# Differential attention heads: the halo queries score 256 keys on each of four column tiles, in one plain fp32 product

## The diff under test

Each of the four copies of the halo queries now scores only the 256 keys that its group of partitions will turn. That is one plain fp32 product per group, 128 rows by 32 columns of the array, moving 256 keys, from k_rows; it stands between the two token blocks of the first half of the values. As the low keys overwrite k_rows, DVE makes both halves of k_lo after these products. A softmax row is now spread over four groups of partitions: each group has its own maximum and sum; they are brought together by a product with a 0/1 matrix (`share_halo`) after the first half of the next head's keys, and ACT and DVE work out a weight for each group (`halo_weights`, `finish_halo`). The halo's rows on DVE and ACT are 256 elements wide and not 1,024, and one transpose replaces four. The two projection slots of the halo scores are gone, and the order after the last head is moved by one gate. The diff without its constants, semaphore names and the renumbering of waits:

```diff
--- before.py
+++ after.py
-GATES_EARLY = 4
+GATES_EARLY = 5
+HALO_GATE = 1
...
-        project(("h", h, 0))
-        project(("h", h, 1))
...
-                 ("qh_hi", [P, P], F32R), ("qh_lo", [P, P], F32R))
-        attn, raw, w_hi, w_lo, h_hi, h_lo, h_own, rstd_x, k_hi, k_lo, q_hi, q_lo, qh_hi, qh_lo = phase(*early)
+                 ("qh", [P, TURN_BLOCK]), ("sel", [P, P]), ("part_stats", [P, 28]))
+        attn, raw, w_hi, w_lo, h_hi, h_lo, h_own, rstd_x, k_hi, k_lo, q_hi, q_lo, qh, sel, part_stats = phase(*early)
+        part_mask, sign_mask, part_weights, part_scratch = (part_stats[:, at:at + PARTS] for at in (0, 4, 8, 12))
+        shared_in = part_stats[:, 16:24]
...
-        df_raw, df_raw_h, df_bias, df_bias_h = (view(at, S) for at in (6 * S, 7 * S, 8 * S, 6 * S))
+        df_raw, df_raw_h, df_bias = (view(at, S) for at in (6 * S, 7 * S, 8 * S))
         df_p = [view(at, S) for at in (2048, 3072)]
-        df_a, df_ph = view(10 * S, S), view(11 * S, S)
+        df_a = view(10 * S, S)
+        df_ph, df_bias_h = (view(at, S // PARTS) for at in (11 * S, 6 * S))
...
-        def by_part(queries):
-
-            return queries[:, :].rearrange("p (i c) -> p i c", i=PARTS)
+        halo_bank, shared_stats = ps[:, SC + 3, 0:S // PARTS], ps[:, SC + 2, 0:2 * PARTS]
 
         def halo_place(m):
 
             rows = slice(64 * m, 64 * m + 64)
-            return rows, (rows, slice(None), slice(HALO * m, HALO * m + HALO))
-
-        def halo_of(key, rows):
-
-            return ps[rows, FILL[key] % 2, 0:HALO].unsqueeze(1).to_broadcast([rows.stop - rows.start, PARTS, HALO])
...
-            def products3(out_ap, hi, lo, keys_at):
-
-                pe.matmul(out_ap, hi, k_hi[keys_at], start=True, stop=False)
-                pe.matmul(out_ap, hi, k_lo[keys_at], start=False, stop=False)
-                return pe.matmul(out_ap, lo, k_hi[keys_at], start=False, stop=True)
...
-                pe.wait_ge(df_turned, PARTS * (h + 1))
+                pe.wait_ge(df_turned, h + 1)
...
+            def share_halo(h):
+
+                pe.wait_ge(df_hstat, h + 1)
+                pe.matmul(shared_stats, sel[:, :], shared_in, start=True, stop=True).then_inc(df_s, 1)
...
+                    share_halo(h - 1)
...
-                def pair_values(i):
+                def pair_values(i, between=None):
...
+                        if between is not None and j == 0:
+                            between()
                     last.then_inc(pj_ready, 1)
 
-                pair_values(0)
-                if h:
-
-                    pe.wait_ge(df_max, 2 * h)
-
-                def halo_scores(i):
-                    key = ("h", h, i)
-                    wait_bank(key)
-                    products3(pj(key, HALF), qh_hi[:, :], qh_lo[:, :],
-                              (slice(None), slice(i * HALF, (i + 1) * HALF))).then_inc(pj_ready, 1)
-
+                def halo_scores():
+
+                    pe.wait_ge(pj_free, FILL["k", h, 1] + 1)
+                    if h:
+
+                        pe.wait_ge(df_max, 3 * h)
+                    keys = k_rows[:, 0:S].rearrange("p (b i) -> p b i", b=NB)
+                    for i in range(PARTS):
+                        part = slice(i * TURN_BLOCK, (i + 1) * TURN_BLOCK)
+                        last = pe.matmul(halo_bank[part], qh[:, :], keys[:, :, part], start=True, stop=True, skip_group_check=True)
+                    last.then_inc(df_s, 1)
+
+                pair_values(0, halo_scores)
 
                 pe.wait_ge(pj_free, FILL["q", h] + 1)
                 for i in range(2):
+                    if i:
+
+                        pe.wait_ge(df_max, 3 * h + 1)
 
                     pe.wait_ge(k_ready, KEYS_NO["k", h, i] + 1)
 
...
                                              start=(n_pass == 0), stop=(n_pass == 2))
                             if i and n_pass == 2:
                                 last.then_inc(df_s, 1)
-                    halo_scores(i)
...
-                if j < GATES_EARLY:
-                    if steps:
-                        steps.pop(0)()
+                if steps:
+                    steps.pop(0)()
+                if j == HALO_GATE:
+                    share_halo(DIFF_H - 1)
...
-            def take_keys(keys):
-
-                def low(key, at):
-                    dve.wait_ge(k_rounded, KEYS_NO[key] + 1)
-                    dve.tensor_tensor(k_lo[:, at], k_rows[:, at], k_hi[:, at].bitcast(F32), ALU.subtract).then_inc(k_ready, 1)
-
-                for i, (key, at, tokens) in enumerate(keys):
-                    take(key, k_rows[:, at], rstd_x[:, tokens])
-                    if i:
-                        low(*keys[i - 1][0:2])
-                low(*keys[-1][0:2])
+            def take_keys(h, i):
+                at = slice(i * HALF, (i + 1) * HALF)
+                take(("k", h, i), k_rows[:, at], rstd_x[:, at])
+
+            def low_keys(h, i):
+
+                at = slice(i * HALF, (i + 1) * HALF)
+                dve.wait_ge(df_s, 4 * h + 1)
+                dve.wait_ge(k_rounded, KEYS_NO["k", h, i] + 1)
+                dve.tensor_tensor(k_lo[:, at], k_rows[:, at], k_hi[:, at].bitcast(F32), ALU.subtract).then_inc(k_ready, 1)
...
+            by_row = idn[:, :].rearrange("p (j i) -> p j i", j=PARTS)
+            dve.tensor_reduce(part_mask, by_row, AX_X, ALU.add).then_inc(lam_ok, 1)
+            dve.tensor_reduce(sel[:, 0:TURN_BLOCK], idn[:, :].rearrange("p (j i) -> p i j", j=PARTS), AX_X, ALU.add).then_inc(lam_ok, 1)
+            dve.wait_ge(lam_ok, 5)
+            dve.tensor_scalar(sign_mask, part_mask, sign, None, ALU.mult)
+            dve.tensor_copy(sel[:, TURN_BLOCK:].rearrange("p (j i) -> p j i", i=TURN_BLOCK), over(sel[:, 0:TURN_BLOCK], PARTS - 1))
...
+            def finish_halo(h):
+
+                dve.wait_ge(df_s, 4 * h + 4)
+                dve.tensor_reduce(neg_all, shared_stats[:, 0:PARTS], AX_X, ALU.min).then_inc(df_neg, 1)
+                dve.wait_ge(df_exp, 4 * h + 4)
+                dve.tensor_tensor_reduce(part_scratch, part_weights, sign_mask, 1.0, 0.0, ALU.mult, ALU.add, own_weight)
+                dve.tensor_tensor_reduce(part_stats[:, 24:28], part_weights, shared_stats[:, PARTS:2 * PARTS], 1.0, 0.0, ALU.mult, ALU.add,
+                                         den_all).then_inc(df_coef, 1)
+                dve.wait_ge(df_coef, 2 * h + 2)
+                dve.reciprocal(rdh, den_all).then_inc(df_rec, 1)
+                dve.wait_ge(df_rec, 2 * h + 2)
+                dve.tensor_scalar(df_ph, df_ph, rdh, own_weight, ALU.mult, ALU.mult).then_inc(df_halo, 1)
+
             def turn_halo(h):
 
                 dve.wait_ge(df_halo, h + 1)
                 if h:
 
                     dve.wait_ge(tb_full, TURN["o", h - 1] + 1)
-                for i in range(PARTS):
-                    part = slice(i * TURN_BLOCK, (i + 1) * TURN_BLOCK)
-                    dve.transpose(df_aT[part, :, OWN:], df_ph[part].rearrange("p (b q) -> p b q", b=NB)[:, :, part]).then_inc(df_turned, 1)
+                dve.transpose(df_aT[:, :, OWN:], df_ph.rearrange("p (b q) -> p b q", b=NB)).then_inc(df_turned, 1)
...
+                    for i in range(PARTS):
+                        part = slice(i * TURN_BLOCK, (i + 1) * TURN_BLOCK)
+                        last = dve.tensor_scalar(df_bias_h[part].rearrange("p (r c i) -> p r c i", r=4, c=2),
+                                                 by_block(df_raw_h[part, i * S // PARTS:(i + 1) * S // PARTS]), 0.5, None, ALU.mult)
+                    last.then_inc(diff_table, 1)
+
+                take_keys(h, 0)
...
+                    finish_halo(h - 1)
...
-                for m in range(2):
-                    rows, at = halo_place(m)
-                    dve.scalar_tensor_tensor(by_part(qh_lo)[at], halo_of(key, rows), DIFF_SCALE, by_part(qh_hi)[at].bitcast(F32),
-                                             ALU.mult, ALU.subtract)
...
-                take_keys([(("k", h, 1), slice(HALF, S), slice(HALF, S))])
+                take_keys(h, 1)
                 next_slope()
+                for i in range(2):
+                    low_keys(h, i)
+                dve.wait_ge(diff_table, 2 * h + 2)
+                dve.tensor_tensor_reduce(df_ph, halo_bank, df_bias_h, 1.0, -3e38, ALU.add, ALU.max, mxh).then_inc(df_max, 1)
                 take_values(h, 0)
-                dve.wait_ge(diff_table, 2 * h + 2)
-
-                def halo_max(i):
-                    key = ("h", h, i)
-                    at = slice(i * HALF, (i + 1) * HALF)
-                    dve.wait_ge(pj_ready, FILL[key] + 1)
-                    dve.tensor_tensor_reduce(df_ph[:, at], pj(key, HALF), df_bias_h[:, at], 1.0, -3e38, ALU.add, ALU.max,
-                                             mxh[:, i:i + 1]).then_inc(pj_free, 1)
-
-                halo_max(0)
+
                 for m in range(2):
-                    dve.wait_ge(df_s, 2 * h + m + 1)
+                    dve.wait_ge(df_s, 4 * h + m + 2)
```

(96 more changed lines are left out.)

## The program it belongs to

```python
def diff_attention(q, k, v, lam, sub_g, lam_init):   # 8 heads, two 64-wide maps per head
...
        s = jnp.einsum('bhcqe,bhcke->bhcqk', qb, kh).astype(jnp.float32) * scale
        s = s - slopes[:, None, None, None] * dist.astype(jnp.float32)
        s = jnp.where(dist >= 0, s, NEG)
        p = jax.nn.softmax(s, axis=-1)
        a = p[:, :, 0] - lam * p[:, :, 1]
        return jnp.einsum('bhqk,bhke->bhqe', a.astype(vh.dtype), vh)
```

## The kernel as it stood

| | |
|---|---|
| time, median of 3 runs | 720.88 us (717.46 to 775.45) |
| the profiled execution: its time / span of the slowest core (core 5) | 718.73 us / 716.9 us |
| spans of the eight cores | 709.4 to 716.9 us |
| mean granted PE clock of core 5 | 0.982 |
| busy: PE, PEld | 691.0 us (96%), 642.2 us (90%) |
| busy: DVE, ACT, POOL | 332.8 us (46%), 198.5 us (28%), 167.0 us (23%) |
| share of PE in the chain that ended last | 90% |
| window 270 to 450 us (differential heads): PE, DVE, ACT, POOL busy | 180.00, 90.80, 41.42, 41.20 us |

### Its profile

The page is one execution under the profiler, slowest core; times in us unless marked ns, Lnnn a source line. Parts: engine busy times, 40 slices in busy tenths (PEclk is TensorE's granted clock), DMA queues, the critical chain, the costliest instruction groups (busy, mean ns, idle before and its releaser), DMA issues.

```text
span 716.9 us, 12224 instructions; the slowest of 8 cores (709.4 to 716.9 us)
## 1 busy us (share of the span) xinstructions
PE 691.0 (96%) x5093; PEld 642.2 (90%) x5093; DVE 332.8 (46%) x735; ACT 198.5 (28%) x429; POOL 167.0 (23%) x111
## 2 busy tenths in 40 slices
PE   5999978999899999999999999999999999999996
PEld 4999978999799988888888898899999889999995
DVE  0872312235556343555545454462222322767775
ACT  4872103341520021213221131222102013443442
POOL 0312400604500430430070060000100003544542
PEclk9998998999999999999999999999999979999999
DMA  8995699404528541072130102106899939899960
GB/s 235 326 316 170 211 289 270 184 2 107 160 59 263 188 137 59 0 235 74 45 118 1 59 24 94 31 20 202 270 324 318 333 127 287 273 308 315 320 225 29
DMA packets 44133, 125.65 MB, mean 175 GB/s; under 512 B 4144, under 2 KB 15280, under 8 KB 43568
## 3 DMA queue, kind: packets, MB, share of 16 engines
q1 hardware_dynamic: 41280, 116.49, 52.7%
q10 hardware_dynamic: 2800, 8.39, 3.1%
HBM read 118.05 MB, written 6.82 MB: 174 GB/s over the span
## 4 chain that ended last, share of the span: by engine, by line
PE 90%; DVE 3%; DMA 3%; ACT 2%; issue 1%; POOL 0%; SPq 0%; DVEq 0%; POOLq 0%; ACTq 0%
PE ps L1235 18%; PE ps L818 8%; PE ps L919 4%; PE ps L907 4%; PE ps L906 4%; PE ps L908 4%; PE ps L802 4%; PE ps L800 4%; PE ps L801 4%; PE ps L863 4%; PE ps L984 3%; PE ps L1046 3%; PE ps L832 3%; PE ps L1063 2%; PE ps L1084 2%; PE ps L1179 2%
## 5 line engine op out<-in xcount | busy, mean ns | idle before, releaser
L1235 PEld LDWEIGHTS ps<-xg,tail_raw 128*128 128x128 f32 x832 | 96.3, 190 | 1.4
L1235 PE MATMUL ps<-xg,tail_raw 128*128 128x130 f32 x832 | 97.2, 275 | 0.0
L688 POOL TENSOR_SCALAR w_hi<-raw 128x1024 fp32r<-128x1024 f32 x22 | 25.9, 1176 | 215.3 <-PE ps L908 121.3
L906 PE MATMUL ps<-w_hi,h_hi 128*128 128x256 f32 x256 | 72.7, 284 | 0.0
L907 PE MATMUL ps<-w_lo,h_hi 128*128 128x256 f32 x256 | 72.4, 283 | 0.0
L908 PE MATMUL ps<-w_hi,h_lo 128*128 128x256 f32 x256 | 72.4, 283 | 0.0
L818 PE MATMUL ps<-h_own,raw 128*128 128x130 f32 x576 | 68.2, 275 | 1.2 <-DVE qp_lo L1478 1.0
L818 PEld LDWEIGHTS ps<-h_own,raw 128*128 128x128 f32 x576 | 66.6, 190 | 2.6 <-issue 2.1
L771 POOL TENSOR_TENSOR d_lo<-tail_raw,d_hi 128x1024 fp32r<-128x1024 f32 x22 | 53.0, 2410 | 48.2 <-ACT d_hi L2140 48.2
L690 POOL TENSOR_TENSOR w_lo<-raw,w_hi 128x1024 fp32r<-128x1024 f32 x24 | 60.0, 2501 | 10.0 <-ACT w_hi L1857 8.2
L1802 DVE TENSOR_TENSOR mm<-cv,ab 128x128 f32<-128x128 f32 x22 | 48.6, 2208 | 25.2 <-ACT cv L2133 25.2
(11 more groups left out here) (276 smaller groups left out, 1371.2 us busy)
## 6 DMA issues: line engine op xcount, KB each, us to landing
tail_raw<-w_stream SPq DMA_DIRECT2D x102, 512.0 KB, 8.1
raw<-w_stream SPq DMA_DIRECT2D x81, 512.0 KB, 5.9
x_by_token<-xt_st ACTq DMA_DIRECT2D x8, 512.0 KB, 8.9
wk<-w_stream SPq DMA_DIRECT2D x8, 512.0 KB, 11.8
raw<-x_by_token SPq DMA_DIRECT2D x8, 512.0 KB, 4.5
attn<-x SPq DMA_DIRECT2D x6, 512.0 KB, 14.7
raw<-w_stream SPq DMA_DIRECT2D x6, 256.0 KB, 9.7
x_more<-x SPq DMA_DIRECT2D x2, 512.0 KB, 11.2
```

Source lines behind the costliest of these rows:

```text
L906: pe.matmul(out_ap, hi[:, k, tokens], w_hi[:, place, k, :], start=(k == 0), stop=False)
L1235: last = pe.matmul(ps[:, pair_bank(key), j * Q:(j + 1) * Q], raw_tile(n)[:, k, :], source[:, k, :], start=(k == 0), stop=(k == NK - 1))
```

## Measured

New time over old: 1.0064, so slower.

The changed kernel takes 724.47 us (median of 7 runs, 721.86 to 725.61), the kernel before 720.26 us (median of its 7 runs, 717.46 to 775.45). The ratio is 1.0064, 95% interval 1.0046 to 1.0083: slower by 0.6%, clear of noise. The profiled execution took 725.21 us; its slowest core is core 3. In some executions, and on the second chip of the experiments in all, cores are granted a lower clock over the whole span (about 0.91 and not 0.98) and take some per cent longer, so the ratio leaves those of the first kind out, and times are set only beside those of the kernel before on the same chip.

The account below looks back on a forecast made before the run. PE, busy 180 of 180 us in the heads' window, was taken as the bound. From 720.26 us, some 7 us saved (0.85 per head, eight heads), with about 1 us allowed for stalls, gave 714.5 us, range 709 to 721.

Parts of the forecast that it names:

- what DVE and ACT save is off the path and worth nothing by itself: In the differential heads: halo rows of 256 and not 1,024 on DVE and ACT gain no time, as PE is busy throughout.
- about 1 us in all: Allowance for PE stalls from low keys that start only after the halo products: about 1 us over the whole kernel.
- The net price of PE's work: PE's matmul list in each differential head: removed less added work saves 0.85 us per head, some 7 us for eight.
- the removed halo products: Six halo products on PE in each head: one set costs 0.88 us, the other about 0.80, together 1.7 us saved.
- the new ones: Eight matmul passes on column tiles per head: 0.44 us, some 0.65 us with entry and exit of the tiling.
- the product with the 0/1 matrix: Two short added passes on PE per head, for eight columns: about 0.2 us by estimate.
- The risk that I named: Low keys start about 316.5, needed at once and about 320.2; in time at 0.69 us each, but one took 2.81 beside POOL.
- The strongest way to the other side: Both low keys collide with POOL's weight rounding in every head; PE waits over 2 us in each of eight, about 732 us.
- seven microseconds: Gain expected over the eight differential heads from PE's shorter list: net 0.85 us per head, some 7 us.

## Afterwards

### Why the prediction was wrong

The prediction was 714.5 us, a gain of just under 1%; it became a loss of 0.6%.

The main cause: a new DVE instruction of 8 columns, the product that lays out the halo rows' maxima and sums, reads two SBUF operands at the moment when POOL subtracts for the next weight tile. In three of the eight heads it took 2.31 us and not 0.16. The values behind it on DVE were late, and PE, which needs them for the attention output of an earlier head, stood still for 2.47 us three times on every core. After 11 of these 24 waits it was granted only about 0.6 of its clock for the next 4.3 us. With the values taken ahead of that product, the stage of the eight heads fell from 325.4 to 316.3 us; with POOL's subtraction held back and DVE's order left alone, to 316.9 us. Before the change it was 321.6 us.

- The step that failed is "what DVE and ACT save is off the path and worth nothing by itself", together with the term of "about 1 us in all" for stalls of PE, which was asked of the low keys alone. DVE's list was shorter (139.5 and not 153.4 us busy in the head stage of core 3), yet its order has a deadline in it: before the change the second block of values was taken 1.07 us before PE asked for it. The change put 3.67 us of delay ahead of it, and I counted none of it. In place of the 1 us stood 8.0 us of waits at the attention output on every core, 0.8 us that these waits cost beyond their recorded length, and 2.3 us for the clock in the mean of the cores.
- The net price of PE's work was right, in part by luck. I had put the removed halo products at 1.7 us per head, the new ones at 0.65 and the product with the 0/1 matrix at 0.2 us, net 0.85; the step between two heads without a wait fell from 30.60 to 29.74 us, 0.86. But the removed ones were worth 1.91 us, as the own queries' scores became shorter by standing together. The new products took 0.57 and 0.13 us, so the pace of column tiles read from the dilated part carried over, and PE's work beside them became some 0.4 us longer, which I had left out. The two misses cancel.
- The risk that I named, the low keys (the low parts of the keys) made late and beside POOL, came once per core at most, and within the 1 us allowed: PE waited 0.73, 0.85 and 0.55 us ahead of the scores of head 0 on three of the eight cores, and never on the other five. In the kernel before, two of the 16 low keys, and not one, took 2.81 us beside POOL, in heads 2 and 4; after the change these ran at 0.69 us, and POOL's work between the heads met the combination of the two maps and the small product.
- The strongest way to the other side that I had named, both low keys held by POOL's weight rounding in every head, had the right mechanism, DVE held by POOL, and the wrong instruction; its price of over 2 us of waiting per case was near the 2.47 measured. It left out the clock: 1.65 us more per wait where it fell.
- Without the long waits, seven microseconds were expected from the stage, and 5.2 (values first) and 4.7 (POOL later) came. Waits of 1.2 and 1.5 us were left. The remaining 0.6 to 0.8 us lies in the same three steps: there a step was 0.51 and 0.59 us longer than its neighbour, for recorded waits of 0.25 and 0.32, so each wait cost some 0.26 us beyond its record, as the long ones did (2.72 for 2.47). What PE does in that time I can't say.
- The rival cause, that the softmax now comes 0.8 us later against the end of the scores, is not enough for the loss: in both of these kernels it was still there, and only the short waits were left. But it has a part in it. It used up most of the 1.07 us to spare, and it let POOL's copy start 0.13 us ahead of the combination of the two maps, which before had started 0.55 us ahead of POOL. Whether the small product would have been held with an earlier softmax, no run shows.

### What to carry to other kernels

Before a change adds an instruction to an engine that is half idle, list what the busy engine will ask of that engine behind the new instruction, and by how much it is early today; here 1.07 us was all. In this kernel a small elementwise instruction with two SBUF operands had no fixed price while POOL worked on SBUF (0.16 or 2.31 us). Put what the busy engine waits for ahead of it, or ask for it later, which each gave 8 to 9 us of the stage back with one line moved. When a profile shows PE waiting, look also at the granted clock behind the wait, on every core, and add it to the price.

### What the hardware showed that I had not expected

- 8 columns took 2.31 us on DVE beside a POOL subtraction of 1,024 columns and 0.16 us without, while an instruction of 512 columns with one operand in PSUM took its usual 0.68 us in the middle of the same subtraction. POOL pays too: the subtraction that began under the long combination took 3.19 to 3.21 us, the two behind it 2.34 to 2.40. And the copy to w_hi took 1.64 us where DVE's combination had started first, and 1.04 us where the copy had, with the combination at 1.28 and 1.99 us.
- A wait of 2.47 us was enough for the granted clock of PE to fall to a mean of 0.60 to 0.64 over the next 4.3 us, and yet 13 of 24 such waits left it at 1.00. Waits of 0.25, 0.32 and 0.47 us left it at 1.00 each time, on all eight cores. The Trainium skill, page "TensorE: Matmul & The Clock Gate", section "What's actually happening", says that the clock passes at one of two rates, set by how busy the engine has lately been; by that, the trace agrees in kind, and no run here tells why equal waits had unequal ends.
